# Expert weights fetched in 4 KB pieces a partition instead of 8 KB

## The diff under test

Each gate/up transfer of half the rows (`KH` rows of k, 8 KB a partition) is split in two transfers of 4 KB a partition, and the down transfer (`FK` = 2 rows of k) is split by k in two of 4 KB. An expert then has six transfers. Every transfer still adds 16 to the semaphore, so the counts that ScalarE waits for double. Source layout, slots, waits before the issues, and all computation stay as they are.

```diff
-                                for h in range(2):
-                                    sp.dma_start(wgu[:, bass.ds(slot, 1), h * KH:(h + 1) * KH, :]
+                                for h, c in itertools.product(range(2), range(2)):
+                                    sp.dma_start(wgu[:, bass.ds(slot, 1), h * KH + c * KH // 2:h * KH + (c + 1) * KH // 2, :]
                                                  .rearrange("p b k n -> p (b k n)"),
-                                                 f["w_exp_gu"][bass.ds(e, 1), :, h, :].rearrange("e p n -> (e p) n"),
+                                                 f["w_exp_gu"][bass.ds(e, 1), :, h, c * D:(c + 1) * D]
+                                                 .rearrange("e p n -> (e p) n"),
                                                  cond=new > 0).then_inc(w_in[q], 16)
                                 sp.wait_ge(down_done, free)
-                                sp.dma_start(wd[:, bass.ds(slot, 1), :, :].rearrange("p b k n -> p (b k n)"),
-                                             f["w_exp_down"][0][bass.ds(e, 1)].rearrange("e (p k) n -> (e p) (k n)", k=FK),
-                                             cond=new > 0).then_inc(w_in[q], 16)
+                                for k in range(FK):
+                                    sp.dma_start(wd[:, bass.ds(slot, 1), k, :].rearrange("p b n -> p (b n)"),
+                                                 f["w_exp_down"][0][bass.ds(e, 1)].rearrange("e (p k) n -> (e p) k n", k=FK)[:, k, :],
+                                                 cond=new > 0).then_inc(w_in[q], 16)
...
-            act.wait_ge(w_in[0], 96)
+            act.wait_ge(w_in[0], 192)
...
-                            act.wait_ge(w_in[q3], i * 96 + (96 if q < 3 else 192))
+                            act.wait_ge(w_in[q3], i * 192 + (192 if q < 3 else 384))
```

More of the change, by code:

```diff
@@ L14 @@
+import itertools
 from contextlib import ExitStack
```

## The program it belongs to

```python
def expert_block(args):
    tok, wts, e = args
    xb = h_pad[tok]
    yb = (jax.nn.silu(xb @ w_gate[e]) * (xb @ w_up[e])) @ w_down[e]
    return yb * wts[:, None]
```

## Baseline

| what | value |
|---|---|
| time, median of 3 runs | 2132.79 us (2132.68 to 2135.28) |
| profiled execution, its own time | 2133.68 us |
| its span in the trace | 2131.9 us |
| TensorE busy | 1888.8 us, 89% of the span |
| VectorE / ScalarE / GpSimd busy | 831.2 / 840.0 / 359.2 us |
| granted clock, mean | 0.942 |
| weight issues, gate/up | 268, of 1024 KB |
| weight issues, down | 134, of 1024 KB |
| issue to landing: row gather / row addition | 8.7 / 9.6 to 9.9 us (median) |
| final stage, reads of `ffn_rows` into `fi_acc` | 16 of 512 KB, 10.2 us to landing |

### One profiled run, no edit

The page is one execution under the profiler, slowest core; times in us unless marked ns, Lnnn a source line. Parts: engine busy times, 40 slices in busy tenths (PEclk is TensorE's granted clock), DMA queues, the critical chain, the costliest instruction groups (busy, mean ns, idle before and its releaser), DMA issues. The chain is left out here.

```text
span 2131.9 us, 40019 instructions
## 1 busy us (share of the span) xinstructions
PE 1888.8 (89%) x12344; PEld 949.9 (45%) x12345; DVE 831.2 (39%) x1510; ACT 840.0 (39%) x1100; POOL 359.2 (17%) x549
## 2 busy tenths in 40 slices
PE   6999999988998899899786799888899899999990
PEld 4434343357665666676334334333333333333330
DVE  6852525734554555310686522212222122222224
ACT  3352525132433343100800155444444455555552
POOL 0030303011110111100012022222222222222220
PEclk8999999979999999999997899999999999999995
DMA  9801000200100100430400687988888899999967
GB/s 385 306 1 29 0 0 0 62 0 3 33 2 2 33 2 2 178 134 0 169 9 0 238 291 256 319 292 280 280 290 281 315 337 357 354 335 332 324 179 255
DMA packets 91291, 355.29 MB, mean 167 GB/s; under 512 B 16320, under 2 KB 38208, under 8 KB 64064
## 3 DMA queue, kind: packets, MB, share of 16 engines
q1 hardware_dynamic: 68384, 285.28, 34.9%
q0 software_dynamic: 19584, 60.31, 12.0%
q10 hardware_dynamic: 3232, 8.42, 1.0%
HBM read 523.32 MB, written 61.87 MB: 274 GB/s over the span
## 5 line engine op out<-in xcount | busy, mean ns | idle before, releaser
L1994 PE MATMUL bank<-hT,ex_xT 128*64 128x512 f32 x1056 | 482.7, 611 | 48.3 <-ACT ex_xT L2063 39.7
L1996 PE MATMUL bank<-ex_wgu,ex_xT 128*64 x1056 | 482.3, 611 | 0.0
L2034 ACT ACTIVATE hT<-ex_wgu 128x2048 f32 x134 | 255.3, 1906 | 96.4 <-DMA ex_wd<-in_w_exp_down 63.1
L1994 PEld LDWEIGHTS bank<-hT,ex_xT 128*64 128x64 f32 x1056 | 143.0, 141 | 318.6 <-issue 268.8
L2009 PE MATMUL bank<-hT,ex_hidT 128*64 128x512 f32 x536 | 246.0, 602 | 2.6 <-ACT hT L2039 2.6
L2012 PE MATMUL bank<-ex_wd,ex_hidT 128*64 x536 | 246.0, 602 | 0.0
L2101 DVE TENSOR_TENSOR ex_sig<-ex_sig,bank 128x256 f32<-128x256 f32 x66 | 27.8, 421 | 538.5 <-ACT ex_sig L2058 538.5
L2058 ACT ACTIVATE ex_sig<-bank 128x256 f32<-128x256 f32 x66 | 25.3, 384 | 323.9 <-PE bank L1996 323.9
L1996 PEld LDWEIGHTS bank<-ex_wgu,ex_xT 128*64 128x64 f32 x1056 | 142.8, 140 | 0.1
L2039 ACT ACTIVATE hT<-ex_wd 128x2048 f32 x67 | 127.4, 1902 | 0.0
L2009 PEld LDWEIGHTS bank<-hT,ex_hidT 128*64 128x64 f32 x536 | 68.3, 137 | 125.6 <-issue 117.7
(11 more groups left out here) (489 smaller groups left out, 3104.8 us busy)
## 6 DMA issues: line engine op xcount, KB each, us to landing
ex_wgu<-in_w_exp_gu SPq DMA_DIRECT2D x268, 1024.0 KB
ex_wd<-in_w_exp_down SPq DMA_DIRECT2D x134, 1024.0 KB
ada_late<-in_w_ada SPq DMA_DIRECT2D x8, 2048.0 KB, 8.2
wada<-in_w_ada SPq DMA_DIRECT2D x8, 1024.0 KB, 10.8
fi_acc<-ffn_rows SPq DMA_DIRECT2D x16, 512.0 KB, 10.2
ffn_rows<-op_zrow SPq DMA_DIRECT2D x10, 512.0 KB, 17.2
mixed<-in_x SPq DMA_DIRECT2D x8, 512.0 KB, 7.7
x_transposed<-hT SPq DMA_DIRECT2D x1, 4096.0 KB, 17.4
```

What stands on the lines that cost most here:

```text
L1994: nc.tensor.matmul(bank[2 + q % 2][HB:P, :], xbT[q % 2][:, k, HB:P], b_gu[:, k * GU:(k + 1) * GU], start=(k == 0), stop=(k == DK - 1))
L1996: last = nc.tensor.matmul(bank[2 + q % 2][0:HB, :], xbT[q % 2][:, k, 0:HB], wgu[:, bass.ds(slot, 1), k, :].rearrange("p b n -> p (b n)"), ...
L2034: nc.scalar.activation(b_gu[:, h * KH * GU:(h + 1) * KH * GU], wgu[:, bass.ds(slot, 1), h * KH:(h + 1) * KH, :].rearrange("p b k n -> p (b ...
```

## A guess before measuring

The prediction took TensorE and the DMA engines as both near their limit in the expert stage, with transfer finishing order deciding losses. It summed 2133 + about 2 = 2135 us, range 2124 to 2150.

## On the chip

The kernel now needs 9.0% more time.

| | before | after |
|---|---|---|
| median of 4 runs | 2134.03 us (2132.68 to 2136.12) | 2323.9 us (2315.75 to 2340.65) |
| ratio | 1 | 1.0899, 95% interval 1.083 to 1.0968 |
| span of the profiled execution | 2131.9 us | 2314.0 us |

The kernel became 190 us slower, 9%. First the stretches of the kernel after, columns as in the earlier trace rows: start:end, length, busy us by engine (TensorE first), granted clock, DMA share, GB/s.

What follows compares the result with a forecast made beforehand.

Steps and rivals of the forecast that it cites:

- the queue has room: SyncE queue, expert stage: doubled issues add some 2 us to the queue's 13.6 us a block, which it can take.
- Some 2 us a block: SyncE queue: three more issues per expert entry, two entries a block, 0.10 us each plus about 0.2 us of address arithmetic.
- 80.6 us together: Expert stage: TensorE waits 40.9 us for ScalarE's weight copy and 39.7 us for ScalarE work queued behind it.
- tenth: Opposite case: sooner additions, smoother sharing or evenly spread packets return a tenth of 80.6 us, giving 2125 us; faster 0.23.
- about 2: Whole kernel: the net loss added to 2133 us to give the forecast of 2135 us.
- 3 to 7 us at most: TensorE's path: 14 late weight loads each landing 0.2 to 0.5 us later cost 3 to 7 us at most.
- No loss of rate from the smaller packets: DMA engines: 4 KB packets cost no rate themselves; the tail moves 4 KB rows at 401 GB/s, the expert stage 341.
- Nobody on TensorE's path waits for: Expert stage: nothing on TensorE's path waits for row gathers and additions; what they gain in engine share, weights lose.
- finish sooner: DMA engines: 4 KB-row gathers and additions would stand behind 4 KB packets instead of 8 KB ones and finish sooner.
- Only the last part of an expert starts about 1 us later: SyncE queue: added issues delay only an expert's last part, by about 1 us, behind data still in flight.

## Looking back

### Why the prediction was wrong

**The main cause.** The kernel got 190 us slower (2134.0 to 2323.9 us) because the SyncE queue, which issues the weight transfers, ran out of time. Its work for a round of four blocks rose from 43.3 to 58.6 us, and a gap of 4.1 us for refetching instructions came on top; the rounds are now 63.2 us, and 62.7 of them are these two. With the same six transfers and the same 4 KB packets, but with SyncE jumping over entries whose expert is already loaded, the kernel took 2135.5 us. With the old 8 KB packets and three added issues an entry that are never taken it took 2289.7 us.

**The step that failed** is "the queue has room": the prediction set 2 us of new issue work against 13.6 us a block and never added up what SyncE does already. It is 43.3 us of a round of 51.7 on average, 10.8 us a block. The largest part is forty table loads a round, whose row reads

```profile
L1873 SPq TENSOR_LOAD <-btab x670: 261/267/1322, 1177.2 to 2053.3; - x168
```

and each of which takes 0.66 us with the register work and the check around it (from one load's start to the next in the records), some 26 us a round. The room could be read from the profile before: SyncE waited 130.0 us for slots in the whole stage, and beside that only once, 24.7 us at its start. With the traces of both kernels the account closes. Added work is 15.3 us a round times 16.5 rounds, 252 us; the refetch is 4.1 us in 16 rounds, 66 us; the waits that vanish are 130.0 less 7.3, 123 us. 252 + 66 - 123 = 195 us, by which SyncE's loop grew. The spans of the two profiled executions differ by 182 us, since less is left to do behind that loop, and the medians by 190. This is an account afterwards, not a forecast. But most of it was there to be read: the records of the kernel before have 0.75 us from one real issue to the next and 0.48 us from one skipped issue to the next, and at these prices 24 added issues a round, about half of them real, come to some 240 us, 110 us more than all the waits for slots. The refetch could not be read there, since the kernel before has none in its steady rounds.

**A term that was mis-sized.** "Some 2 us a block" for three more issues an entry was 3.8 us (15.3 over 4). The prediction took 0.10 us for an issue and 0.2 us for its addresses; in the records of the changed kernel it is 0.74 us from one real issue to the next and 0.47 us from one skipped issue to the next. The 0.10 us is the median of a mix, just over half of it skipped ones. In the kernel with three transfers in which SyncE jumps over the entries with nothing to load, every issue is real, and the row reads

```profile
L1896 SPq DMA_DIRECT2D ex_wgu<-in_w_exp_gu x128: 342/350/710, 1185.0 to 1981.8; - x128
```

so about 0.35 us is the price of a real issue, without its register work.

**A term that was missing.** The prediction had nothing on instructions. The loop body grew from 271 to 367 executed instructions and began to be fetched anew in every round, five packets of 8 KB, while the DMA engines ran dry. With the long body alone, its new part never entered, the kernel took 2169.4 us beside 2136.3, so this and the 3.0 us of branches a round are worth about 33 us.

**A wait that was counted twice.** "80.6 us together" added TensorE's wait of 40.9 us for the copied weights and its wait of 39.7 us for the ScalarE work behind the copy. The first is that of its weight loads and the second that of its products, and in the records they are the same stretches of time: the products that they stand before show 48.3 us of idle time in all. So the weights cost TensorE about half of what the prediction set, and the "tenth" of it that might come back was about 5 us and not 8. This did not bring the miss. Nor did the "about 2" of its sum follow from the "3 to 7 us at most" before it, but either is far from 190.

**What held, and what held in part.** "No loss of rate from the smaller packets" held for the peaks, 426 GB/s in a stretch of the changed kernel and 437 in that of the kernel before. It did not hold quite: the weight queue's 285.3 MB took 34.9% of 2131.9 us before and 34.0% of 2314.0 us after, 744 and 787 us of the 16 engines, 6% more. With 4 KB packets but only three issues an expert the kernel took 2163.5 us, 27 above its before, of which SyncE's dearer issues take a part. "Nobody on TensorE's path waits for" gathers and additions fits: the waits that grew are those for weights, 63.1 to 261.5 us. That gathers and additions would "finish sooner" behind shorter packets was not seen where the engines are as full as before: in the kernel with 4 KB packets and three issues they took 9.3 and 9.6 to 9.7 us to landing, before 8.7 and 9.6 to 9.9. Packet size, which the prediction spent most of its words on, was a side matter. "Only the last part of an expert starts about 1 us later" fails with "the queue has room": a lateness of the issuing queue is not paid once an expert but is carried from round to round.

**Why nothing hid it.** Where SyncE is the slowest, the DMA share falls (1.00 to 0.79 from 1810 to 1970 us) and so does TensorE's busy time (160 to 133.6 us). TensorE's granted clock fell with its idle time, from a mean of 0.942 to 0.916 in the profiled executions, and the same gate/up products took 39 us more.

The Trainium skill ("DMA: Bandwidth & Descriptors", section "Issuing engines are not separate DMA queues") says that the time a sequencer takes to initiate a DMA is usually small relative to the DMA. The trace agrees for a single one: 0.34 us for a real issue of 512 KB in the changed kernel, beside 10.2 us from issue to landing for the 512 KB reads of the final stage before. What bound was the sum on one queue, with forty table loads a round around it.

### What to carry to other kernels

Before adding instructions to a queue that only issues, add up its work for one pass of the loop and compare it with its waits over the same stretch; the total of its waits is the most room that there can be. Not all of it can be used: with the body only made longer SyncE still waited 45.7 us for slots, and the kernel was 33 us slower. The page does not count such work as busy, so the queue looks free. Where issues are conditional and often skipped, a jump over the loads and issues can be worth more than a condition on each: here 54 us, with the transfers of the kernel before (2134.3 to 2080.3 us). Look at the packets of the instruction queue after any change that makes an unrolled loop longer.

### What the runs showed of the hardware that I had not expected

A loop body that is longer is fetched again in each pass whether or not its new part is executed: 271 executed instructions, no fetches in the steady loop; 279 executed with three never-entered issues an entry, five packets of 8 KB and a gap of 4.9 us a round. With the jump over loaded entries some 200 instructions are executed a round, in a long body, and it is fetched anew too. With 391 executed instructions in a shorter, rolled body there were no fetches again. So it is the length in memory that counts here, not the number executed. Where between the two lengths the edge lies was not measured.

An issue whose condition is false is not free: 0.08 us for itself and about 0.47 us with its register work, from one to the next in the trace (four in a row take 1.50 us from the first start to the last end). Added to the kernel before, 24 that are never taken brought 12.6 us of work a round, about 0.5 us each. It moves no packet, but the page's HBM line counts it. Kernel with three skipped issues an entry added:

```profile
HBM read 734.08 MB, written 61.87 MB: 347 GB/s over the span
```

Kernel with three transfers and the jump:

```profile
HBM read 303.12 MB, written 61.87 MB: 175 GB/s over the span
```

The kernel before has 523.32 MB, and the weight queue's 285.28 MB are the same in all three. 402 skipped issues of 0.524 MB are 210.8 MB, the first difference; 210 of 1.049 MB are 220.2 MB, the second. So that line can't be taken for traffic where issues are conditional; the queue lines can.
